# Twenty merge iterations inside the attention instead of sixteen, merge weights re-read as bf16 from DRAM, and u ahead of zb in the first pass

### What does this kernel compute?

```python
h = jnp.einsum('bsd,dn->bsn', x, w_in[l]) + b_in[l]
c_q, c_kv, k_pe, z_a, u, v, z_b, g_a, g_b = split_columns(h)   # widths 384,128,32,512,512,512,512,1024,1024
y_a = mla_attention(c_q, c_kv, k_pe, ...) * jax.nn.silu(z_a)   # causal, 8 heads, 96-wide keys, 64-wide values
y_b = spatial_gating(u, v, ...) * jax.nn.silu(z_b)             # gelu(u) * (tril(W_s) layer_norm(gelu(v)) + b)
merged = (jax.nn.sigmoid(g_a) * jnp.einsum('bsc,cd->bsd', y_a, w_oa[l])
          + jax.nn.sigmoid(g_b) * jnp.einsum('bsc,cd->bsd', y_b, w_ob[l]))
x = layer_norm(DN_ALPHA * x + jnp.einsum('bsd,de->bse', merged, w_out[l]), ln_g[l], ln_b[l])
```

### What was edited?

Iterations 0 to 15 stay as they were, 16 to 19 are (m, 2) for m 0 to 3 and also go among the attention; 20 to 31 are (m, 3), (m+4, 2), (m+4, 3) for m 0 to 3. The weights are thus passed over in 20 rounds of three groups, 8 of them first uses. A first use is loaded as f32 and cast as before, and its bf16 slot is then written to the DRAM tensor `merge_w`; every later round reads the bf16 group from there straight into its ring slot, with no cast. A merge tile may be planned only once its block of y_a is there by the clock model, and six constants of that model have other values. In the first of the four passes over zb and u, u comes ahead of zb, on scalar too, and the banks of the two are exchanged for that pass. The rest of the diff (semaphores, waits by the new numbering) is left out.

```diff
@@ -59,16 +59,22 @@
 ZORD = (3, 0, 1, 2)
 ONE_PAIR = 4
 SUMS_COPIED = 16
-EARLY = 16
+EARLY = 20
+MERGES = ([(m, tc) for m in range(8) for tc in (0, 1)] + [(m, 2) for m in range(4)]
+          + [at for m in range(4) for at in ((m, 3), (m + 4, 2), (m + 4, 3))])
+ROUNDS = list(range(8)) + list(range(4)) + [0, 4, 1, 5, 2, 6, 3, 7]
+SERVES = [it // 2 if it < 16 else it - 8 if it < 20 else 12 + 2 * ((it - 20) // 3) + ((it - 20) % 3 + 1) // 2
+          for it in range(32)]
+ENDS = [max(it for it in range(32) if SERVES[it] == n) for n in range(20)]
 
 
 EXP_TIME = {512: 0.594, 384: 0.489, 256: 0.383, 128: 0.275}
 REDUCE_TIME = {512: 0.68, 384: 0.556, 256: 0.413, 128: 0.286}
 LAST = 30
-FROM = 15
-P_STARVED, P_SCORE, P_VALUES = 0.4, 0.178, 0.081
-P_SWEEP, P_SWEEP0, P_FORCE = 0.07, 0.0, 0.245
-P_TILE, P_TILE0, P_WHOLE = 0.02, 0.1, 5.817
+FROM = 16
+P_STARVED, P_SCORE, P_VALUES = 1.167, 0.169, 0.491
+P_SWEEP, P_SWEEP0, P_FORCE = 0.063, 0.0, 0.318
+P_TILE, P_TILE0, P_WHOLE = 0.016, 0.059, 11.096
 
 
 def columns(u, j):
@@ -188,8 +194,8 @@
 
     for p in range(4):
         if p == 0:
-            plan += [(what, 0, tc) for what, tc in (("zb", 0), ("zb", 1), ("zb", 2), ("u", 0), ("u", 1), ("u", 2),
-                                                    ("zb", 3), ("u", 3))]
+            plan += [(what, 0, tc) for what, tc in (("u", 0), ("u", 1), ("u", 2), ("u", 3),
+                                                    ("zb", 0), ("zb", 1), ("zb", 2), ("zb", 3))]
             continue
         for tc in range(NT):
             plan += [("mix", p - 1, tc), ("zb", p, tc)]
@@ -231,7 +237,8 @@
             choice.append((clock.wait(item) - P_SWEEP * late + P_SWEEP0, 2, item))
         if turn is None and clock.gated.get(7, clock.pe + 1) <= clock.pe and group % 2 == 0:
             turn = group
-        if turn is not None and tile < len(tiles):
+        if turn is not None and tile < len(tiles) and 4 * MERGES[tiles[tile][1]][1] + 3 in clock.gated and (
+                clock.gated[4 * MERGES[tiles[tile][1]][1] + 3] <= clock.pe):
             what, it, part = tiles[tile]
             if what == "ga" and part == 0:
                 wide = group == len(groups)
@@ -283,6 +290,7 @@
     ln_b = din("ln_b", [1, D_])
     columns = din("columns", [128, 304])
     consts = din("consts", [128, 2176])
+    merge_w = nc.dram_tensor("merge_w", [24, 128, 1024], BF16, kind="Internal").ap()
     out = nc.dram_tensor("out", [S_, D_], F32, kind="ExternalOutput").ap()
 
...
@@ -469,25 +479,19 @@
         for k in range(4):
             v_in = piece(w_v[k], 1024, wV[:, 2 * k:2 * k + 2, :], 512)
 
-        g_in = [0] * 60
+        g_in = [0] * 36
 
         def group(i):
-            g_in[i] = piece(w_g[i if i < 36 else i - 24], 1024, ring(i), 128)
+            g_in[i] = piece(w_g[1 - i if i < 2 else i], 1024, ring(i), 128)
 
         def group_of(it, r_):
 
-            return 12 + 24 * (it // EARLY) + 3 * merge_of(it)[0] + r_
-
-        for i in range(36 + NRING):
+            return 12 + 3 * SERVES[it] + r_
+
+        for i in range(36):
             group(i)
-        o_in = []
-        for m in range(7):
-            for r_ in range(3):
-                if 36 + NRING + 3 * m + r_ < 60:
-                    group(36 + NRING + 3 * m + r_)
-            o_in.append(piece(w_o[m], 1024, wOut[:, m, :], 0))
-        o_in.append(piece(w_o[7], 1024, wOut[:, 7, :], 0))
-        NLATE = g_in[36 + NRING + 2] - 1
+        o_in = [piece(w_o[m], 1024, wOut[:, m, :], 0) for m in range(8)]
+        NLATE = o_in[0] - 1
 
         def stage(i):
             if i < NE:
...
         QBANK, VBANK = (0, 1, 2, 3, 7, 6), (2, 3, 7, 6)
 
+        def zb_bank(n):
+
+            return n % 3 + (3 if n < 4 else 0)
+
+        def u_bank(n):
...
+
+            return n % 3 + (0 if n < 4 else 3)
+
+        def kept(w, i):
+
+            w.wait_ge(d_keep[i % NRING], 16 * ((i - 12) // NRING + 1))
+
+        def group_there(w, i):
+
+            if i < 36:
+                w.wait_ge(g_cast, g_in[i])
+            else:
+                w.wait_ge(d_again[i % NRING], 16 * ((i - 36) // NRING + 1))
+
         def group_done(w, i):
 
-            if i < 8:
+            if i < 2:
+                w.wait_ge(p_zb if i else p_u, 4)
+            elif i < 8:
                 w.wait_ge(p_u if i % 2 else p_zb, 4 * (i // 2) + 4)
             elif i < 12:
                 w.wait_ge(p_za, 4 * (i - 8) + 4)
             else:
-                half, m = divmod((i - 12) // 3, 8)
-                w.wait_ge((p_ga, p_gb, p_b)[(i - 12) % 3], EARLY * half + 2 * m + 2)
+                w.wait_ge((p_ga, p_gb, p_b)[(i - 12) % 3], ENDS[(i - 12) // 3] + 1)
 
         def heads(u):
...
                                 in_=nmT[u % NU][32 * b:32 * b + 4, :]).then_inc(d_row[u % NU], 16)
 
+            def keep(i):
+
+                w.wait_ge(g_cast, g_in[i])
+                e.dma_start(out=merge_w[i - 12], in_=wbf[:, (i % NRING) * 1024:(i % NRING + 1) * 1024]).then_inc(
+                    d_keep[i % NRING], 16)
+
+            def again(i):
+
+                source = ROUNDS[(i - 12) // 3] * 3 + i % 3
+                group_done(w, i - NRING)
+                kept(w, source + 12)
+                if i - NRING < 36:
+                    kept(w, i - NRING)
+                e.dma_start(out=wbf[:, (i % NRING) * 1024:(i % NRING + 1) * 1024], in_=merge_w[source]).then_inc(
+                    d_again[i % NRING], 16)
+
             for s_ in plan:
                 if s_[0] == "max" and s_[2] == len(unit_groups(UNITS[s_[1]][0])) - 1:
                     scatter_row(s_[1])
                 g = closes(s_)
                 if g is not None:
-                    load(g_in[g + NRING + 2] - 1)
+                    if g + NRING + 2 < 36:
+                        load(g_in[g + NRING + 2] - 1)
+                    if 12 <= g + 2 < 36:
+                        keep(g + 2)
+                    if g + NRING >= 36:
+                        again(g + NRING)
             w.wait_ge(p_pv, NSLOT)
             e.dma_start(out=lnG, in_=ln_g.partition_broadcast(128)).then_inc(d_ln, 16)
             e.dma_start(out=lnB, in_=ln_b.partition_broadcast(128)).then_inc(d_ln, 16)
@@ -630,13 +675,16 @@
 
             w.wait_ge(g_ya, 32)
             w.wait_ge(g_add, EARLY)
-            rows_in = 0
-            for i in range(NLATE, len(pieces)):
-                load(i)
-                if i % 2 == 0 and rows_in < NX:
-                    load_rows(rows_in)
-                    rows_in += 1
-            for t in range(rows_in, NX):
+            first = min(i for i in range(36, 73) if not any(closes(s_) == i - NRING for s_ in plan))
+            load(o_in[0] - 1)
+            load(o_in[1] - 1)
+            for m in range(8):
+                for i in range(first + 3 * m, min(first + 3 * m + 3, 72)):
+                    again(i)
+                if m < 6:
+                    load(o_in[m + 2] - 1)
+                load_rows(m)
+            for t in range(8, NX):
                 load_rows(t)
...
@@ -786,22 +836,15 @@
                     gated(s_[1])
                 elif s_[0] == "b" and s_[3] == 1:
                     add(s_[1])
-                if s_[0] in ("ga", "gb", "b") and closes(s_) is not None:
+                if s_[0] in ("ga", "gb", "b") and closes(s_) is not None and closes(s_) + NRING < 36:
                     cast_group(closes(s_) + NRING)
 
             w.wait_ge(p_s, NSLOT)
-            for m in range(8):
-                add(EARLY + 2 * m)
-                for r_ in range(3):
-                    if r_ == 2:
-                        add(EARLY + 2 * m + 1)
-                    if 36 + NRING + 3 * m + r_ < 60:
-                        cast_group(36 + NRING + 3 * m + r_)
-                if m < 7:
-                    cast(o_in[m] - 1)
-                if m == 6:
-                    cast(o_in[7] - 1)
-                if m == 6:
+            for it in range(EARLY, 32):
+                add(it)
+                if (it - EARLY) % 3 != 1:
+                    cast(o_in[(it - EARLY) // 3 * 2 + (it - EARLY) % 3 // 2] - 1)
+                if it == 28:
                     w.wait_ge(d_ln, 32)
                     e.tensor_scalar(out=lnG, in0=lnG, scalar1=32.0, scalar2=None, op0=ALU.mult).then_inc(g_ln, 1)
 
...
@@ -1065,19 +1108,23 @@
                 if s_[0] == "zb":
                     p, tc = s_[1:]
                     n = 4 * p + tc
-                    w.wait_ge(g_cast, g_in[2 * p])
-                    if n == 2:
-                        w.wait_ge(a_v, V_DONE[2])
+                    w.wait_ge(g_cast, g_in[2 * p if p else 1])
+                    if n < 3:
+                        w.wait_ge(a_v, V_DONE[3 + n])
+                    if 4 <= n < 7:
+                        w.wait_ge(a_u, 4)
                     w.wait_ge(a_zb, n - 2)
-                    project(ring(2 * p), tc, ps[:, n % 3, :]).then_inc(p_zb, 1)
+                    project(ring(2 * p if p else 1), tc, ps[:, zb_bank(n), :]).then_inc(p_zb, 1)
                 elif s_[0] == "u":
```

(62 more changed lines are left out.)

### What did one profiled run look like?

How to read it: one execution, slowest core, us unless ns; L and a number is a source line. 1 busy time by engine, 2 the same in 40 slices (tenths; PEclk the granted TensorE clock), 3 DMA queues, 4 the chain that set the end, 5 groups by cost and what they waited for, 6 DMA issues and landing times.

```text
span 692.0 us, 11635 instructions; the slowest of 8 cores (686.1 to 692.0 us)
## 1 busy us (share of the span) xinstructions
PE 633.2 (92%) x3164; PEld 288.7 (42%) x3226; DVE 408.9 (59%) x642; ACT 421.3 (61%) x707; POOL 284.3 (41%) x290
## 2 busy tenths in 40 slices
PE   3798988988999988999999999999999899999993
PEld 1243433433445544444444444444444444444441
DVE  4856667713336578888667667666672222325776
ACT  0466765765554378878878877777687522224663
POOL 3655235713442124121224313141232557673886
PEclk9999999999999999999999999999999999999997
DMA  8983133401112210000022021120302499931944
GB/s 241 303 281 92 30 92 115 131 1 62 62 63 91 62 32 1 2 2 1 1 92 79 15 92 61 31 73 20 93 1 92 152 287 328 309 141 40 291 162 176
DMA packets 30477, 72.73 MB, mean 105 GB/s; under 512 B 3536, under 2 KB 15824, under 8 KB 30288
## 3 DMA queue, kind: packets, MB, share of 16 engines
q1 hardware_dynamic: 29984, 71.54, 32.5%
q10 hardware_dynamic: 432, 0.45, 0.3%
HBM read 61.43 MB, written 8.39 MB: 101 GB/s over the span
## 4 chain that ended last, share of the span: by engine, by line
PE 79%; issue 5%; DMA 5%; ACT 4%; DVE 3%; POOL 1%; another core or an unknown queue 1%; DVEq 0%; SPq 0%; ACTq 0%; POOLq 0%
PE ps L826 28%; PE ps L1108 9%; PE ps L1009 8%; PE ps L1055 8%; PE ps L1140 8%; PE ps L1121 7%; PE ps L968 4%; DMA wst<-xTc 4%; PE ps L841 2%; ACT tmp L1295 1%; DVE mx L1516 1%; DMA wst<-w_v 1%; PE ps L1111 1%; PE ps L1012 1%; PE ps L988 1%
## 5 line engine op out<-in xcount | busy, mean ns | idle before, releaser
L826 PE MATMUL ps<-xTb,wbf 128*128 128x512 bf16 x879 | 209.9, 381 | 6.7 <-ACT tmp L1258 3.6
L1295 ACT ACTIVATE tmp<-ps 128x512 bf16<-128x512 f32 (+1 forms) x320 | 160.4, 531 | 53.7 <-PE ps L1108 23.5
L1516 DVE TENSOR_REDUCE mx<-ps 128x2 f32<-128x1024 f32 x96 | 116.2, 1221 | 35.4 <-PE ps L1009 35.1
L826 PEld LDWEIGHTS ps<-xTb,wbf 128*128 128x128 bf16 x896 | 85.4, 98 | 106.1 <-issue 7.3
L1108 PE MATMUL ps<-qT,kT 97*128 97x512 bf16 (+1 forms) x320 | 111.0, 348 | 10.0 <-ACT tmp L1295 5.9
L1121 PE MATMUL ps<-tmp,Vp 128*128 128x512 bf16 (+3 forms) x298 | 100.3, 346 | 0.0
L1009 PE MATMUL ps<-kT,qT 96*128 96x512 bf16 (+2 forms) x320 | 89.3, 349 | 2.8 <-DVE mx L1516 1.6
L773 POOL TENSOR_TENSOR tmp<-tmp,ZA 128x512 f32<-128x512 f32 x16 | 20.3, 1266 | 146.1 <-ACT tmp L1308 146.1
L1520 DVE TENSOR_REDUCE mx<-ps 128x1 f32<-128x128 f32 (+3 forms) x128 | 56.6, 485 | 38.0 <-PE ps L1012 37.8
L665 POOL CAST wbf<-wst 128x1024 bf16<-128x1024 f32 x49 | 50.7, 1043 | 34.7 <-PE ps L826 31.5
L1493 DVE SCALAR_TENSOR_TENSOR Vp<-Vp,ps 128x512 f32<-128x512 f32 x32 | 21.9, 688 | 62.3 <-PE ps L1055 57.3
(11 more groups left out here) (155 smaller groups left out, 906.7 us busy)
## 6 DMA issues: line engine op xcount, KB each, us to landing
wst<-w_g SPq DMA_DIRECT2D x49, 512.0 KB, 3.8
out<-xTb SPq DMA_DIRECT2D x15, 512.0 KB, 2.9
tmp<-w_g SPq DMA_DIRECT2D x11, 512.0 KB, 8.6
kT<-x SPq DMA_DIRECT2D x8, 512.0 KB, 6.9
wst<-xTc SPq DMA_DIRECT2D x7, 512.0 KB, 8.4
wst<-w_o SPq DMA_DIRECT2D x7, 512.0 KB, 8.2
qT<-xTc SPq DMA_DIRECT2D x6, 512.0 KB, 10.4
ZA<-x SPq DMA_DIRECT2D x5, 512.0 KB, 8.9
```

The costliest lines, as they stand in the source:

```text
L826: i = e.matmul(dst, lhsT=lhsT[:, dk, :], rhs=xTb[:, dk, ts(tc)], start=dk == 0, stop=dk == 7)
L1295: e.activation(out=PT[slot % NP][:, c0:512], in_=ps[:, slot % 2, c0:512], func=AF.Exp, scale=QSCALE).then_inc(a_exp, 1)
L1516: e.tensor_reduce(out=mx[u % 2][:, 2 * i:2 * i + 2, seg], in_=ps[:, b:b + 2, :], axis=X, op=ALU.max).then_inc(v_max, 1)
```

### How fast was the old version?

| what | value |
|---|---|
| time, median of 3 runs | 694.83 us (694.17 to 696.22) |
| the profiled execution's own time | 693.54 us |
| its span, slowest core | 692.0 us (the cores: 686.1 to 692.0) |
| PE busy | 633.2 us, 92% |
| ACT busy | 421.3 us, 61% |
| DVE busy | 408.9 us, 59% |
| POOL busy | 284.3 us, 41% |
| DMA | 72.73 MB, mean 105 GB/s |
| chain that ended last | PE 79%, issue 5%, DMA 5%, ACT 4%, DVE 3% |

### What was predicted before the run?

The kernel was taken to be bound almost everywhere by TensorE: 694.8 - 3.6 (scalar wait) - 1.2 (clock) - 2 (attention holes) = 688.0 us; 0.4 us for small new waits made 688.4 us, range 684.5 to 693.0.

### Did it help?

Run time stayed within half a per cent, up by 0.47%.

The change made the kernel slower: 698.02 us (median of 16 runs, 696.26 to 700.22) against 695.0 us, ratio 1.0047 with a 95% interval of 1.0032 to 1.0062. Three of the 16 runs of the kernel before (732 to 777 us) fell in a slower state of the chip, which counts in the medians given here and not in the ratios. In the two profiled executions the medians of the cores rose from 689.0 and 688.5 us on the two dies to 692.0 and 691.5 us.

A forecast was written before the change was run, and what follows sets the result against it.

The forecast's parts named there:

- u ahead of zb: First pass over zb and u: TensorE's 3.6 us wait for scalar's eviction goes, plus 1.2 us counted for the clock.
- the clock: 20 us around the scalar wait: granted clock 0.92 and 0.91 staying at 1.00 returns 1.7 us, of which 1.2 counted.
- Four iterations in the holes of the attention: Attention: four moved merge iterations fill TensorE idle of 1.6 us (320 to 450) and 2.2 us (450 to 540); 2 us counted.
- The bf16 copies: Merge weights: copies spare GpSimd casts for which TensorE does not wait; worth nothing themselves.
- small new waits: No place given: 0.4 us added to the sum of 688.0 us.
- Late read-backs: Tail: weights landing late, ten groups by 1.6 us each, about 704 us; unlikely; slower by over 0.3% given 0.09.
- The time left for a read-back: Tail: starts when the group five back is finished, 32 matmuls or 7.0 us ahead of use; staged 512 KB loads took 8.6 us.
- Half the bytes should land sooner: Tail: reason for holding late read-backs unlikely, against staged 512 KB loads that took 8.6 us to land.

### Why was the prediction wrong?

The main cause of the slowdown: the change gained about 7.5 us before the tail (4 up to the first score matmul, 3.5 in the attention, medians of the cores) and lost about 10.5 us in the tail (the merge iterations behind the attention) and in w_out, because two orderings in the shortened tail made TensorE wait: GpSimd's last cast of w_out's weights stood behind the last addition, and read-backs of merge weights stood behind larger transfers in the DMA queue. With both put right the same kernel took 689.0 us instead of 698.0 us; the kernel before took 695.5 us beside it.

- **u ahead of zb was to save 4.8 us, 3.6 of a wait for scalar and 1.2 of the clock.** It held: TensorE no longer waits the 3.4 to 3.6 us for scalar, and the granted clock from 150 to 170 us is 1.00 on all cores, where the slowest core before had 0.92 and 0.91. The clock was to be won back on five cores only: on the other three it was 1.00 behind the same wait. Alone in the kernel before, the swap took 695.5 to 691.75 us, 3.7 us by the medians and 5.0 us by the ratio of 0.9928 (0.9904 to 0.9952). The load of a new activation table, which the swap takes out of this wait, lasts 1.28 us in the traces; the Trainium skill, page "ScalarE: Activation LUTs", section "What ACT_TABLE_LOAD costs", has about 1283 ns, and the trace agrees.
- **Four iterations in the holes of the attention were to save 2 us.** The attention, less their 20.7 us of matmuls, became about 3.5 us shorter, and a new wait of 1.1 us appeared at the hand-over, since the first iteration behind the attention now needs the y_a that GpSimd finishes last. With the stalls repaired, these iterations and the copies took the kernel from 691.75 us, with the swap alone, to 689.0 us. The intervals of the two runs overlap, but 3.5 us less 1.1 us, from the traces, is 2.4 us, so this step held as far as can be told.
- **The bf16 copies were to be worth nothing, with 0.4 us for small new waits.** This term of the sum failed: new waits and the slower matmuls behind them cost about 10.5 us, not 0.4 us (1.1 us of them is the wait for y_a of the step above). It went by TensorE not waiting for casts in the kernel before, and not by the order in which GpSimd and the DMA queue do their work behind the change.
- **What it left out altogether: the last cast of w_out.** Before, the last two groups of w_out were cast two additions before the end. The new loop casts the last one behind the last addition, and that addition waits for vector, which waits for TensorE's last product. So w_out waited 3.7 us on each of the eight cores, and its matmuls took 55.0 to 57.9 us where 55.0 to 55.1 us is what they take without the wait. With only this cast moved ahead of the addition the kernel took 693.06 us: 5.0 us came back. It could be read from the diff: vector's multiplication, one addition and one cast in a row, 0.70 + 1.26 + 0.99 us in the chain, with TensorE idle beside them.
- **Late read-backs were named as the strongest way to the slower side, and held unlikely.** They happened, but not as told. It was said that with ten groups each 1.6 us late the time would be about 704 us; one to three were late, by 0.7 to 5.0 us a core in all. The time left for a read-back was put at 7.0 us, from the moment its slot comes free to its use. That held for the last one on the slowest core, which took 8.16 us to land and made TensorE wait 1.57 us; the first had only 4.5 us left, because it was issued late, behind a wait for the end of the attention and two 512 KB loads, and it took 7.66 us and made TensorE wait 3.45 us. "Half the bytes should land sooner" failed because the 256 KB did not travel alone: the later ones stood behind a 512 KB load of w_out and 512 KB of x rows. The read-backs of the whole kernel landed in 3.2 us at the median. Reordering the queue alone, with the same bytes, took the kernel from 698.0 to 693.6 us and left one wait of 1.2 us on one core and none on the other seven. The Trainium skill, page "DMA: Bandwidth & Descriptors", section "Queues, rings and completion order", says that each DMA engine consumes the descriptors of one ring in ring order; by that rule a small transfer pays for what is queued ahead of it, and the reordering agrees: on one core the first read-back behind the attention landed in 4.6 us instead of 7.7 us and the last in 4.4 us instead of 8.2 us.
The trace agrees on this core, where the first eight matmuls behind the wait started 0.42 us apart and later ones 0.22 us; on three of the eight cores the wait of 3.7 us ahead of w_out was followed by no slower matmul.

Not tried: the constants of the planner's clock model were changed together with the four iterations, so the 3.5 us won in the attention are not split between the two. The two halves of the queue's reordering, the first read-back ahead of the wait for the attention and the later ones ahead of w_out loads and x rows, were only run together.

### What carries over to other kernels?

When work is moved out of a stage that was never short of anything, that stage gets shorter and everything that used to hide in it has to be timed again: for each transfer, cast and addition behind the move, ask what stands ahead of it in its own engine's program. A producer that another engine needs first goes ahead of one that waits for the last result. A transfer that can start only when a buffer comes free should be issued first at that moment, ahead of larger ones that have time.

### What did the runs show of the hardware?

- The same wait of 3.7 us ahead of w_out left its 256 matmuls at 55.0 to 55.1 us on three cores of the changed kernel and stretched them to 56.3 to 57.9 us on the other five; in the run with only the queue reordered all eight took 56.4 to 57.8 us. Without the wait it was 55.0 to 55.1 us on each core of four kernels (the kernel before, the same with the swap alone, and the two with the cast moved). So the price of such a wait varies from core to core, from nothing to 2.9 us on top of the wait. It was the same in the kernel before: behind the wait of 3.4 to 3.6 us for scalar, between 150 and 160 us, five cores show a granted clock of 0.83 to 0.92 in one or both of the windows 150 to 160 and 160 to 170 us, and three show 1.00 in both.
- A read-back of 256 KB took between 2.7 and 8.2 us to land in the tail of one core: 2.7 us where nothing had been issued for 6 us ahead of it (587.50 us), 7.7 and 8.2 us right behind 1 MB of other loads.
